# VectorE's work ordered anew around the down products of a Strassen feed-forward

**Profile.** The page is one execution under the profiler, slowest core; times in us unless marked ns, Lnnn a source line. Parts: engine busy times, 40 slices in busy tenths (PEclk is TensorE's granted clock), DMA queues, the critical chain, the costliest instruction groups (busy, mean ns, idle before and its releaser), DMA issues.

```text
span 1354.8 us, 21949 instructions; the slowest of 8 cores (1087.0 to 1354.8 us)
## 1 busy us (share of the span) xinstructions
PE 1224.1 (90%) x8532; PEld 1120.7 (83%) x8532; DVE 833.8 (62%) x1362; ACT 482.9 (36%) x834; POOL 569.9 (42%) x425
## 2 busy tenths in 40 slices
PE   4799999999996898899899998699989899999997
PEld 3688888888884887888788888699987788999997
DVE  4756566656668467665665656876623877665443
ACT  3533333333334433434343323232425666502001
POOL 3656566656666586864566644200003333001000
PEclk6799999999998899999999999799999899999999
DMA  5323233333321322232222216566322112698980
GB/s 136 93 80 102 91 102 102 102 96 102 101 93 32 116 86 80 94 93 79 77 94 94 94 60 195 167 188 204 109 90 82 47 63 94 202 325 253 293 265 17
DMA packets 49729, 162.39 MB, mean 120 GB/s; under 512 B 6992, under 2 KB 9424, under 8 KB 49616
## 3 DMA queue, kind: packets, MB, share of 16 engines
q1 hardware_dynamic: 46176, 158.40, 37.7%
q10 hardware_dynamic: 3440, 2.48, 0.6%
HBM read 159.17 MB, written 1.70 MB: 119 GB/s over the span
## 4 chain that ended last, share of the span: by engine, by line
PE 75%; DVE 10%; issue 5%; POOL 4%; ACT 3%; DMA 1%; SPq 0%; DVEq 0%; ACTq 0%; POOLq 0%
PE ps L2605 30%; PE ps L2622 13%; PE ps L3512 8%; PE ps L3055 7%; PE ps L3041 6%; PE ps L3029 5%; PE ps L3641 3%; DVE low L2489 2%; DVE first_x L2697 1%; DMA raw<-in_w_tiles 1%; PE ps L3579 1%; DVE xop_low L2567 1%; POOL wb_low L2996 1%; ACT gh L2682 1%; DVE taps_l L3123 1%
## 5 line engine op out<-in xcount | busy, mean ns | idle before, releaser
L2605 PE MATMUL ps<-xop_high,high 128*128 128x256 f32 x1232 | 355.6, 289 | 37.6 <-DVE low L2489 24.8
L2605 PE MATMUL ps<-xop_low,high 128*128 128x256 f32 x1232 | 353.0, 287 | 0.0
L2605 PE MATMUL ps<-xop_high,low 128*128 128x256 f32 x1232 | 352.9, 286 | 0.0
L2605 PEld LDWEIGHTS ps<-xop_high,high 128*128 128x128 f32 x1232 | 241.0, 196 | 41.6 <-DVE low L2489 22.5
L2605 PEld LDWEIGHTS ps<-xop_low,high 128*128 128x128 f32 x1232 | 241.1, 196 | 1.2 <-issue 0.5
L2605 PEld LDWEIGHTS ps<-xop_high,low 128*128 128x128 f32 x1232 | 240.8, 195 | 0.0
L2489 POOL TENSOR_TENSOR low<-raw,high 128x512 fp32r<-128x512 f32 x88 | 121.7, 1404 | 275.0 <-ACT high L2480 275.0
L2489 DVE TENSOR_TENSOR low<-raw,high 128x512 fp32r<-128x512 f32 x220 | 194.9, 903 | 17.8 <-ACT high L2480 8.2
L2480 ACT CAST high<-raw 128x512 fp32r<-128x512 f32 x308 | 169.2, 618 | 92.9 <-POOL raw L2463 76.8
L2622 PE MATMUL ps<-gh,dhigh 128*128 128x512 f32 x352 | 150.6, 428 | 56.4 <-DVE first_x L2697 26.1
L2622 PE MATMUL ps<-gl,dhigh 128*128 128x512 f32 x352 | 145.0, 412 | 0.0
(11 more groups left out here) (228 smaller groups left out, 2256.6 us busy)
## 6 DMA issues: line engine op xcount, KB each, us to landing
raw<-in_w_tiles SPq DMA_DIRECT2D x86, 512.0 KB, 4.4
draw<-in_w_tiles SPq DMA_DIRECT2D x44, 512.0 KB, 4.8
tail_k<-in_w_tiles SPq DMA_DIRECT2D x40, 512.0 KB, 5.9
wb_raw<-in_w_tiles SPq DMA_DIRECT2D x31, 512.0 KB, 5.0
tail_b<-in_w_tiles SPq DMA_DIRECT2D x30, 512.0 KB, 5.8
wc_raw<-in_w_tiles SPq DMA_DIRECT2D x23, 512.0 KB, 4.5
tail_c<-in_w_tiles SPq DMA_DIRECT2D x20, 512.0 KB, 5.8
wa_raw<-in_w_tiles SPq DMA_DIRECT2D x18, 512.0 KB, 5.2
```

The source lines that it names most:

```text
L2605: mm = pe.matmul(product_region(J, p), w(J, UNIT_OF[p])[:, rows], x[:, p, kb, :], start=(p in (0, 2, 3) and kb == 0 and k == 0), stop=(kb ...
```

**Starting point.**

- time, median of 3 runs: 1358.66 us (1354.19 to 1448.63)
- the profiled execution: 1356.82 us, span 1354.8 us on core 7
- cores 0 to 3, spans: 1087.0 to 1098.5 us
- cores 4 to 7, spans: 1350.3 to 1354.8 us
- TensorE busy, core 7: 1224.1 us, 90% of the span
- VectorE, ScalarE, GpSimd busy: 833.8, 482.9, 569.9 us
- granted TensorE clock, core 7: 0.956 on average
- up matmuls (L2605): 22.2 to 817 us after the start
- window 405 to 436 us, the turn between the passes: TensorE busy for 18.96 of 31.00 us

**Task.**

```python
def swiglu_half(x, w_up, w_down):
    gate, up = jnp.split(jnp.einsum('btd,df->btf', x, w_up), 2, axis=-1)
    return jnp.einsum('btf,fd->btd', jax.nn.silu(gate) * up, w_down)

def decoder_layer(x, k_past, v_past, conv_buf, p):
    x = layer_norm(ALPHA * x + 0.5 * swiglu_half(x, p['w_ff1_up'], p['w_ff1_down']), p['ln1_g'], p['ln1_b'])
    h = jnp.einsum('btd,de->bte', x, p['w_in'])
    q, k, v, conv_in, gates = jnp.split(h, SPLIT_POINTS, axis=-1)
    ...
    mix = jnp.einsum('btd,de->bte', g_a * y_a + g_b * y_b, p['w_out'])
    x = layer_norm(ALPHA * x + mix, p['ln2_g'], p['ln2_b'])
    x = layer_norm(ALPHA * x + 0.5 * swiglu_half(x, p['w_ff2_up'], p['w_ff2_down']), p['ln3_g'], p['ln3_b'])
    return x, k, v, new_buf
```

**Modification.** VectorE issues the eight adds of a group with nothing between them. The low parts that stood there move: those of products 0, 1 and 2 of the next odd tile go into the even tile, those of 3 and 4 behind the adds. The low parts of the down tiles go from GpSimd to VectorE, at the head of the even tile. ScalarE splits the next tiles one tile earlier and in another order of products, GpSimd sums both following tiles in its turn, the layer norm of the first pass is spread over even tiles, and at the turn between the passes fewer token parts stand among the adds. After the passes, one key tile's low part is made earlier.

```diff
+            HIGH_ORDER = (0, 4, 5, 3, 1, 2, 6)
...
-            def low_down(pool, G, k):
-                pool.wait_ge(L["d_high"], 2 * G + k + 1)
+            def low_down(dve, G, k):
+                dve.wait_ge(L["d_high"], 2 * G + k + 1)
                 for h in range(2):
                     half = slice(h * HALF_TILE, (h + 1) * HALF_TILE)
-                    pool.tensor_tensor(dlow[:, k, half], draw[:, k, half], dhigh[:, k, half].bitcast(F32), ALU.subtract) \
+                    dve.tensor_tensor(dlow[:, k, half], draw[:, k, half], dhigh[:, k, half].bitcast(F32), ALU.subtract) \
                         .then_inc(L["d_low"], 1)
...
-            def x_free(eng, t):
+            def x_free(eng, t, p):
                 if t:
-                    eng.wait_ge(L["up_used"], 7 * FT)
+                    eng.wait_ge(L["up_used"], 7 * (FT - 1) + p + 1)
...
+            def norm_step(dve, G, n):
+                if G == FG + 2:
+                    norm_centre(dve, 0, lnr[:, :], range(2 * n, 2 * n + 2))
+                elif G == FG + 6:
+                    norm_scale(dve, 0, range(2 * n, 2 * n + 2))
+
+            def odd_up_dve(dve, J):
+
+                low_some(dve, J + 1, 0, 1)
                 combine(dve, J, 0)
-                low_some(dve, follower, (1,))
+                low_some(dve, J + 1, 2)
                 combine(dve, J, 1)
-                low_some(dve, follower, (2,))
+                low_some(dve, J + 1, 3)
                 combine(dve, J, 2)
-                low_some(dve, follower, (3, 4))
+                low_some(dve, J + 1, 4)
                 combine(dve, J, 3)
...
+            def even_up_dve(dve, J, G):
+
+                low_down(dve, G, 0)
+                combine(dve, J, 0)
+                norm_step(dve, G, 0)
+                low_down(dve, G, 1)
+                combine(dve, J, 1)
+                norm_step(dve, G, 1)
+                combine(dve, J, 2)
+                norm_step(dve, G, 2)
+                low_some(dve, J + 1, 0)
+                combine(dve, J, 3)
+                hidden(dve, J, 0)
+                norm_step(dve, G, 3)
+                low_some(dve, J + 1, 1, 2)
+                combine(dve, J, 4)
+                hidden(dve, J, 1)
+                hidden_low(dve, J)
...
-            def group_up_act(act, J, follower, downs=()):
-
-                high_some(act, follower, range(5))
+            def odd_up_act(act, J, G):
+
+                high_down(act, G, 0)
+                high_down(act, G, 1)
                 silu_act(act, J, 0)
...
+            def even_up_act(act, J):
+
+                high_some(act, J + 1, HIGH_ORDER[:5])
+                silu_act(act, J, 0)
+                high_some(act, J + 1, HIGH_ORDER[5:])
                 silu_act(act, J, 1)
                 hidden_high(act, J)
...
-                            group_up_act(act, J + 1, None)
-                            high_some(act, J + 2, range(7))
+                            even_up_act(act, J + 1)
+                            high_some(act, J + 3, HIGH_ORDER)
...
                         if 2 * g + 2 < FT:
-                            group_up_dve(dve, J + 1, None)
-                            for d, some in enumerate(((0, 1), (), (2,), (), (3,), (), (4,), ())):
-                                low_some(dve, J + 2, some)
+                            even_up_dve(dve, J + 1, G)
+                            for d in range(KB):
                                 add_down(dve, G, d)
+                            low_some(dve, J + 2, 3, 4)
                         elif t == 0:
                             for c in range(2):
                                 tokens_dve(dve, 1, c)
                             for d in range(KB):
-                                if d < 7:
-                                    for c in range(2):
-                                        tokens_low(dve, 1, d, c)
+                                if d < 6:
+                                    tokens_low(dve, 1, d // 2, d % 2)
                                 add_down(dve, G, d)
-                            group_up_dve(dve, FT, FT + 1)
...
-                        if J + 1 < 2 * FT:
-                            low_pair(pool, J + 1)
-                        for k in range(2):
-                            low_down(pool, G, k)
                         if g == FG - 1 and t == 0:
                             for c in range(2):
                                 tokens_pool(pool, 1, c)
-                        if J + 2 < 2 * FT:
-                            sum_weights(pool, J + 2)
-                            low_pair(pool, J + 2)
-                        if 2 * g + 2 < FT and J + 3 < 2 * FT:
-                            sum_weights(pool, J + 3)
+                        for follower in (J + 2, J + 3):
+                            if follower < 2 * FT:
+                                sum_weights(pool, follower)
+                                low_pair(pool, follower)
...
                 norm_centre(dve, 1, ps[:, 6, :])
+                low_tile(dve, "k1", 0)
                 conv(dve, 1)
```

More of the change, by code:

```diff
@@ L2482, in low_weights @@
             def low_weights(eng, J, p):
-                eng.wait_ge(L["w_high"], 7 * J + p + 1)
+                eng.wait_ge(L["w_high"], 7 * J + (HIGH_ORDER.index(p) if J else p) + 1)
                 if p in (0, 1, 4):
@@ L2523, in tokens_dve @@
                 x_landed(dve, t, 1, c)
-                x_free(dve, t)
+                x_free(dve, t, 3)
                 dve.tensor_tensor(xop_raw[:, 3, PAIRS[c], :], corner(t, 0, T1, c), corner(t, 0, T0, c), ALU.subtract) \
@@ L2534, in tokens_pool @@
                 x_landed(pool, t, 1, c)
-                x_free(pool, t)
+                x_free(pool, t, 2)
                 pool.tensor_tensor(xop_raw[:, 2, PAIRS[c], :], corner(t, 1, T1, c), corner(t, 0, T1, c), ALU.subtract) \
                     .then_inc(L["t_pool"], 1)
+                x_free(pool, t, 5)
                 pool.wait_ge(L["t_dve"], 4 * t + 2 * c + 2)
@@ L2548, in tokens_high @@
                     x_landed(act, t, k, c)
-                    x_free(act, t)
+                    x_free(act, t, p)
                     x = corner(t, k, cols, c)
@@ L2718, in keep_mean, with norm_centre @@
                 act.copy(lnr[:, :], ps[:, bank, :]).then_inc(L["l_moved"], 1)
-            def norm_centre(dve, t, mean):
+            def norm_centre(dve, t, mean, some=range(KB)):
                 if t:
@@ L2724, in norm_centre @@
                     dve.wait_ge(L["l_moved"], 1)
-                for kb in range(KB):
+                for kb in some:
                     dve.wait_ge(L["acc"], KB * (FG * (t + 1) - 1) + kb + 1)
@@ L2759, in norm_rstd, with norm_scale @@
                 act.activation(lnr[:, :], lns[:, :], ACT.Exp, scale=-0.5).then_inc(L["l_rstd"], 1)
-            def norm_scale(dve, t):
+            def norm_scale(dve, t, some=range(KB)):
                 dve.wait_ge(L["l_rstd"], t + 1)
                 dve.wait_ge(L["const_in"], 16 * len(SHARED_CONSTS))
-                for kb in range(KB):
+                for kb in some:
                     dve.wait_ge(L["l_cent"], KB * t + kb + 1)
@@ L2790, in forward_pe, with low_some @@
                             norm_var(pe, 0, 6)
-            def group_up_dve(dve, J, follower):
-                low_some(dve, follower, (0,))
+            def low_some(dve, J, *products):
+                if J < 2 * FT:
+                    for p in products:
+                        low_weights(dve, J, p)
+            def norm_step(dve, G, n):
[5 more added lines that the diff above has]
+                low_some(dve, J + 1, 0, 1)
                 combine(dve, J, 0)
-                low_some(dve, follower, (1,))
+                low_some(dve, J + 1, 2)
                 combine(dve, J, 1)
-                low_some(dve, follower, (2,))
+                low_some(dve, J + 1, 3)
                 combine(dve, J, 2)
-                low_some(dve, follower, (3, 4))
+                low_some(dve, J + 1, 4)
                 combine(dve, J, 3)
@@ L2805, in group_up_dve @@
                 hidden_low(dve, J)
[L2807 to L2810, removed]
+            def even_up_dve(dve, J, G):
[15 more added lines that the diff above has]
+                hidden_low(dve, J)
             def high_some(act, J, products):
-                if J is not None:
+                if J < 2 * FT:
                     for p in products:
                         high_weights(act, J, p)
-            def group_up_act(act, J, follower, downs=()):
-                high_some(act, follower, range(5))
+            def odd_up_act(act, J, G):
+                high_down(act, G, 0)
+                high_down(act, G, 1)
                 silu_act(act, J, 0)
-                high_some(act, follower, range(5, 7))
-                for G, k in downs:
-                    high_down(act, G, k)
+                silu_act(act, J, 1)
+                hidden_high(act, J)
+            def even_up_act(act, J):
```

(69 more changed lines are left out.)

**Predicted.** TensorE was taken to set the pace in the first feed-forward part on cores 4 to 7. Costs of 68 us against gains of 36 + 7 + 4 = 47 us gave about 21 us slower: 1379 us, between 1335 and 1400 us.

**Effect.** Run time went up by 4.6%.

The changed kernel takes 1419.15 us (median of 4 runs, 1418.84 to 1419.71) against 1357.14 us for the kernel before in the same session: a ratio of 1.0465, with a 95% interval of 1.0443 to 1.0487. It is slower by 62 us.

The account below looks back on a forecast made before the run.

Parts of the forecast that it names:

- VectorE's eight adds with nothing between them save about 1.8 us a group: Down stage: first add comes 1.28 us sooner and later waits go, about 1.8 us a group, 36 us in 20 groups.
- The even tile loses 2 us to the down tiles' low parts beside GpSimd's sums: Head of even tile: second combination ready 9 us into the tile instead of 7, so product 5 waits about 2 us.
- The low parts ahead of the last combination take back most of what the first add gained, 1.4 of 1.8 us: Even tile on VectorE: low parts push the first add out again, costing 1.4 of the adds' 1.8 us a group.
- 7 us at the turn: Between the passes: adds wait for two token parts less and 5.05 us leaves GpSimd's queue, about 7 us less.
- 4 us behind the passes: After the passes: the earlier key tile gives perhaps 4 us.
- The term for the group: Each of 20 groups: 3.4 us of costs against 1.8 us gained by the adds, 1.6 us more.

**Why the direction was right and the size was wrong.**

**The main cause.** The change put the low parts (subtractions of 128x512) of products 1 and 2 of the next odd tile ahead of the last combination of the even tile on VectorE. There they run beside GpSimd's own subtractions, 2.61 us for two instead of 1.28, and behind weights that have only just landed. They hold up the last combination, hidden, the first add and with it the third down output, for which TensorE then stands idle for 3.36 us instead of 1.89 (3.2 against 1.9 us on average of the 20 groups); after that wait its granted clock is 0.50 for 2.8 us. With these two low parts moved behind the adds and nothing else changed, the ratio to the kernel before went from 1.0465 to 0.998 (0.9929 to 1.0031). The second cost is that of the down tiles' low parts on VectorE, about 1.8% (0.998 to 0.9805 when they went back to GpSimd as well). Against both stands a gain of about 2% from the rest of the change, so that taking away the first cost alone brings the time back to where it was.

**VectorE's eight adds with nothing between them save about 1.8 us a group: right, as far as it can be told.** With the low parts of products 1 and 2 moved behind the adds and the down tiles' low parts back on GpSimd, a group took 32.24 us against 33.80, and the kernel 0.9805 (0.9764 to 0.9847) of the time before; the earlier splits, which stayed in, are not separated from the adds by any run. The changed kernel itself never saw this gain, since its first add came later instead of sooner.

**The even tile loses 2 us to the down tiles' low parts beside GpSimd's sums: the mechanism was right, the size a little high, and partly by luck.** The second two of these four subtractions took 3.01 us instead of 1.28, nearly as forecast. In the group that was read, product 5 waited 0.70 us and the two up tiles grew by 0.95 us, not 2, as the first two subtractions still ran before the weights had landed, 5.25 us after their load and not 4.4. TensorE comes to product 5 about 7.2 us into the tile; the second combination, which it awaits, was ready after 4.8 us before the change and 7.9 us after it, where the prediction had 7 and 9. Over the 18 pairs of up tiles between down products the mean growth was 1.6 us, but 12.5 of those 29.5 us lie in the two pairs with layer-norm steps between the low parts of the down tiles, which the prediction put at nothing; in these two, product 5 waits 4.75 and 3.91 us. No run moves those steps alone. With the down tiles' low parts back on GpSimd and nothing else changed the shortest time was still 1.027 of that of the kernel before.

**The low parts ahead of the last combination take back most of what the first add gained, 1.4 of 1.8 us: this step failed.** The prediction let the down stage end a little better than before, by 0.4 us. In the group that was read it lost 2.5 us (13.81 to 16.30 us), and over the 20 groups 1.6 us each (288.2 to 319.3 us). Two things were left out. The first is the size of the hold-up: the low parts do not only cancel the earlier start of the first add, they push it 1.5 us further out. Running beside GpSimd is most of that: with GpSimd's pair moved behind its sums and VectorE's order kept, the two took 1.29 us and the ratio fell to 1.0137 (1.0114 to 1.0159). The second is the clock: 1.55 us in the group that was read, at the lower level after the longer wait. With the wait filled by repeated matmuls, the six outputs went back from 10.03 to 8.48 us and the ratio to 1.0296 (1.027 to 1.0322), so the clock cost the changed kernel about 23 us. It fell before the change too, in 9 of 20 groups after waits of 1.89 us, against 16 of 20 after it, so that it makes about 14 us of the loss (an estimate: 16 falls of 1.6 us less 9 of 1.3 us). It does not follow from the length of one wait alone: after another wait of 3.36 us it stayed at 1.00.

**The sum.** Forecast: 1.6 us more in each of 20 groups, less 7 us at the turn and 4 us behind the passes, 21 us in all. Measured: 3.0 us on average in a group (3.44 us in the one that was read), 11.8 us more where the passes begin and at the end of the second, which the forecast put at nothing, 5.8 us back at the turn and 3.6 us back behind the passes, 63 us of span. The term for the group was too small by half, and that is about 29 of the 41 us of the miss. Both gains were near; that the second comes from the earlier key tile, no run shows, and with the same core compared it was 4.6 to 7.1 us. Slower was the way that was forecast, but slower by over 2% had been given a chance of only 0.35.

**VectorE beside GpSimd.** One subtraction with both inputs in SBUF lasts 0.69 us on VectorE alone and 1.2 to 1.8 us beside GpSimd, GpSimd's sums go from 1.29 to 1.73 us, and the adds, which read PSUM, stay at 0.69 us either way. The Trainium skill, "SBUF — State Buffer", section "SBUF: two separate sides", says that VectorE with two SBUF inputs and a GpSimd instruction that reads SBUF take a shared port in turn, the later one waiting; the traces agree, with 2.61 us for two subtractions beside GpSimd and 1.29 us with GpSimd idle.

**What to carry to other kernels.**

Work taken off one critical stretch has to land where nothing awaits it: ask not whether an engine has room in a stage, but which instruction of the critical path stands behind the new one in its list, and what that new one waits for itself. When one engine is relieved, work out what it now starts earlier and whom that meets; here GpSimd, freed of 5.05 us, met VectorE exactly where VectorE's new work had been put. Price a wait that grows at the matmul engine with what follows it: its clock may fall, which here doubled the time of one output after the wait, and count how often it falls already before the change. And read more groups than one: here two groups of 20 that also carry layer-norm work held a third of the loss.

**What the runs showed of the hardware.**

The lower clock does not follow from the length of one wait alone. In the changed kernel one group waited 3.36 us before its third down output and kept the clock; with the down tiles' low parts back on GpSimd one group waited 2.41 us and lost it. The stretch of that group's third output (us; busy and count of TensorE's matmuls and weight loads, VectorE, ScalarE and GpSimd; granted clock, DMA share, GB/s):

```profile
226.39:229.10 2.71, 2.71 (x6) 2.15 (x7) 0.55 (x1) 1.85 (x4) 2.71 (x3) 0.50 0.00 0
```

The granted clock was 0.50 behind it. The group of the changed kernel that kept it, its matmul that waited:

```profile
160.51 0.50 PE L2624 MATMUL ps<-gh,dhigh 128*128 128x512 f32 x1 [3.36 <-DVE first_x L2699]
```

Its 36 matmuls took 8.46 us. The kernel before waited 1.9 to 2.2 us in this place in each of its 20 groups; the clock stayed up in 11 of them and fell in 9, to 0.53 in the stretch of 2.84 us behind one wait of 1.89 us. And unneeded matmuls can pay: about 2.7 us of them a group made the changed kernel shorter by 1.6%.
